# Third output product moved ahead of the first chunk's matrices, and residual additions on GpSimd from copies by ScalarE, in a hybrid RWKV-7 and dilated-attention trunk

### Which function is being tuned?

```
def rwkv7_time_mix(x, v_first, norm_g, mu, w_r, w_k, w_v, w0, w1, w2, a0, a1, a2,
                   g1, g2, k_k, k_a, r_k, lnx_g, lnx_b, w_o, v_mix):
    h = rms_norm(x, norm_g)
    dx = jnp.pad(h, ((0, 0), (1, 0), (0, 0)))[:, :-1] - h
    xr, xw, xk, xv, xa, xg = (h + dx * mu[i] for i in range(6))
    r = xr @ w_r
    k = xk @ w_k
    v = xv @ w_v
    ...
    o = wkv7_scan(rh, decay, kh, vh, -kk, kk * ah)    # state update token by token, per head of 64
    ...                                               # head norm, bonus, gate g
    y = (o + bonus.reshape(Bn, Sn, Dn)) * g.astype(f32)
    return y.astype(x.dtype) @ w_o, v_first

    # in the layer:  x = x + y @ w_o
```

### What was edited?

Piece 2 of the output product moves ahead of the matrices of chunk 0; piece 3 alone stays between the chunks, and its bank is 1 in place of 0. VectorE's four residual additions in each of the groups 1 to 3 go. ScalarE copies each piece from PSUM into one of two SBUF buffers (`product`), pieces 0 to 2 ahead of its own copies of chunk 0's matrices and piece 3 ahead of those of chunk 1, and GpSimd adds the copy into x, all four ahead of its masking of the matrices. The additions of the last group's output stay on VectorE. Waits that stood for VectorE's addition now stand for ScalarE's copy. Left out below is only that one start-up semaphore got another name.

```diff
--- before.py
+++ after.py
@@ -108,6 +108,7 @@
         onec = sb("onec", [P, P])
         mhalf = sb("mhalf", [P, 16])
         small = sb("small", [P, 64])
+        product = sb("product", [P, 2, 512])
         xv_hi_ = ctx.enter_context(nc.sbuf_tensor("xv_hi", [P, KT * T], F32R))
         ring = raws.enter_context(nc.sbuf_tensor("ring", [P, 6144], F32))
         raws.close()
@@ -232,7 +233,7 @@
         mix_lo = wmix_low[:, :, :].rearrange("p a d -> p (a d)").rearrange("p (i n) -> p i n", i=4)
         rw_hi, kw_hi, ow_hi = x_hi[:, 2, :], w_hi[:, 0, :], w_hi[:, 1, :]
         HALVES = (slice(0, KT * T // 2), slice(KT * T // 2, KT * T))
-        WO_BANKS, WO_LAST = (0, 1, 7, 0), (0, 1, 5, 7)
+        WO_BANKS, WO_LAST = (0, 1, 7, 1), (0, 1, 5, 7)
         EARLY = 2
         MB, MK = (3, 4), (2, 5)
 
@@ -599,7 +600,7 @@
                 for r in tiles:
                     for j in halves_:
                         if r == 1 and j == 1 and it < NGRP:
-                            pe.wait_ge(S("dve_xadd"), it * 4 - 3)
+                            pe.wait_ge(S("act_wo"), it * 4 - 2)
                         o = bank[(WO_BANKS if it < NGRP else WO_LAST)[2 * r + j]]
                         for n in range(2):
                             cut = slice(j * 512, (j + 1) * 512)
@@ -681,11 +682,12 @@
                     values([early - 1])
                     pe.wait_ge(S("act_sa"), it + 1)
                     product_o(it, [0])
+                    product_o(it, [1], halves_=[0])
                 pe.wait_ge(S("dve_scaled"), it + 1)
                 for c in range(2):
                     if c == 1:
                         if behind:
-                            product_o(it, [1])
+                            product_o(it, [1], halves_=[1])
                         else:
                             values([early - 1])
                     for banks, src, read in ((MB, bP, "dve_mats"), (MK, kP, "act_mats")):
@@ -715,7 +717,7 @@
                         if n == 0:
                             pe.wait_ge(S("dve_rkr"), it + 1)
                             if behind:
-                                pe.wait_ge(S("dve_xadd"), it * 4)
+                                pe.wait_ge(S("act_wo"), it * 4)
                             mm(bank[7], halves, rkr.rearrange("p n t -> p (n t)")).then_inc(S("pe_bonus"), 1)
                         mm(bank[5][:, n * T:(n + 1) * T], g2s[:, 0, n * P:(n + 1) * P], tg[:, 0, :], True, False)
                         m = mm(bank[5][:, n * T:(n + 1) * T], g2s[:, 1, n * P:(n + 1) * P], tg[:, 1, :], False, True)
@@ -740,8 +742,8 @@
                 for l in range(1, LEVELS - 1):
                     for q in range(2):
                         pe.wait_ge(S("dve_T"), it * 10 + 2 * l + q - 1)
-                        if l == 1 and q == 0 and behind:
-                            pe.wait_ge(S("dve_xadd"), it * 4)
+                        if l == 1 and behind:
+                            pe.wait_ge(S("act_wo"), it * 4 if q else it * 4 - 3)
                         for u in range(4 * q, 4 * q + 4):
                             for hb in BLK:
                                 m = mm(bank[q][hb, u % 4 * HD:(u % 4 + 1) * HD], M[hb, u, 0, hb], Tc[hb, u, :])
@@ -1104,7 +1106,7 @@
                 for j in halves_:
                     i = 2 * r + j
                     if stage == 0:
-                        act.wait_ge(S("dve_xadd"), 4 * NGRP - 4 + i + 1)
+                        act.wait_ge(S("dve_xadd"), i + 1)
                     elif stage == 1:
                         act.wait_ge(S("dve_ffn"), JOIN_TURNS.index((r, j)) + 1)
                     else:
@@ -1205,7 +1207,16 @@
                     decays()
                 if not behind:
                     act.wait_ge(S("pool_zeros"), 2)
+                def copy_output(i):
+                    act.wait_ge(S("pe_wo"), it * 4 + (i - 3))
+                    if it > 1 or i > 1:
+                        act.wait_ge(S("pool_xadd"), it * 4 + (i - 5))
+                    A(product[:, i % 2, :], bank[WO_BANKS[i]], ACT.Copy).then_inc(S("act_wo"), 1)
+
                 for c in range(2):
+                    if behind:
+                        for i in ((0, 1, 2), (3,))[c]:
+                            copy_output(i)
                     for h in range(2):
                         act.wait_ge(S("pe_mats"), it * 8 + (4 * c + h + 3))
                         A(M[:, 4 * c + h:4 * c + 4:2, 2:4, :], bank[MK[h]].rearrange("p (u m t) -> p u m t", u=2, m=2), ACT.Copy).then_inc(S("act_mats"), 1)
@@ -1646,11 +1657,11 @@
                 step(m)
                 tt(y, y, bo, ALU.add).then_inc(S("dve_y"), 1)
 
-            def add_output(it, quarters=range(4)):
-                for i in quarters:
-                    dve.wait_ge(S("pe_wo"), it * 4 + (i - 3))
-                    xv_ = x[:, i // 2, (i % 2) * 512:(i % 2 + 1) * 512]
-                    tt(xv_, bank[(WO_BANKS if it < NGRP else WO_LAST)[i]], xv_, ALU.add).then_inc(S("dve_xadd"), 1)
+            def add_last_output(i):
+                dve.wait_ge(S("pe_wo"), NGRP * 4 + (i - 3))
+                dve.wait_ge(S("pool_xadd"), 4 * NGRP - 4)
+                xv_ = x[:, i // 2, (i % 2) * 512:(i % 2 + 1) * 512]
+                tt(xv_, bank[WO_LAST[i]], xv_, ALU.add).then_inc(S("dve_xadd"), 1)
 
             def group(it, behind=True, ahead=True):
 
@@ -1776,8 +1787,6 @@
                 if not behind:
                     q.mark(dve.tensor_copy(pl[:, :, :], par[:, two, lg:lg + 2]))
                     low_half("xk", 1)
-                if behind:
-                    add_output(it, [0, 1])
                 def turn_blocks(h):
                     dve.transpose(Tc[:, 4 * h:4 * h + 4, :].rearrange("p u t -> p (u t)"),
                                   Uc[:, 4 * h:4 * h + 4, :].rearrange("p u t -> p (u t)")).then_inc(S("dve_T"), 1)
@@ -1797,8 +1806,6 @@
                     m.then_inc(S("dve_U"), 1)
                     dve.wait_ge(S("dve_U"), it * 12 + c + 1)
                     turn_blocks(c)
-                    if behind and c == 0:
-                        add_output(it, [2, 3])
                     if not behind and c == 0:
                         dve.wait_ge(S("act_x_hi"), 2)
                         dve.wait_ge(S("pe_r"), 1)
@@ -1864,8 +1871,8 @@
                 low_part(wpj[:, u % 2, 1, :], rawh[u % RAWS], wpj[:, u % 2, 0, :], "dve_w_lo")
 
             gate_output(NGRP, 0)
-            norm_output(NGRP, 1, lambda: add_output(NGRP, [0]))
-            add_output(NGRP, [1])
+            norm_output(NGRP, 1, lambda: add_last_output(0))
+            add_last_output(1)
             gate_output(NGRP, 1)
 
             def add_out(i):
@@ -1890,9 +1897,9 @@
 
                 if layer == 0:
                     half_norm(0, 0, 1, 16)
-                    add_output(NGRP, [2])
+                    add_last_output(2)
                     rows_lo(0)
-                    add_output(NGRP, [3])
+                    add_last_output(3)
                     half_norm(0, 1, 1, 16)
                     rows_lo(1)
                     gu_lo(1, 1, base)
@@ -2092,6 +2099,10 @@
             pool.wait_ge(s_const, 16)
             pool.tensor_copy(Uc, eye2).then_inc(S("pool_eye"), 1)
             for it in range(NGRP):
+                for i in range(4 if it > 0 else 0):
+                    pool.wait_ge(S("act_wo"), it * 4 + (i - 3))
+                    rows_, cols_ = i // 2, slice(i % 2 * 512, (i % 2 + 1) * 512)
+                    pool.tensor_tensor(x[:, rows_, cols_], product[:, i % 2, :], x[:, rows_, cols_], ALU.add).then_inc(S("pool_xadd"), 1)
                 for h in range(2):
                     us = slice(4 * h, 4 * h + 4)
                     pool.wait_ge(S("act_mats"), it * 4 + 2 * h + 2)
...
```

More of the change, by code:

```diff
@@ L1517, in _ @@
             dve.wait_ge(S("dve_ones"), 1)
-            dve.memset(mhalf[:, :], -0.5).then_inc(S("dve_mhalf"), 1)
+            dve.memset(mhalf[:, :], -0.5).then_inc(S("dve_ones"), 1)
             for hp in (slice(LG - P, HD), slice(HD, P)):
@@ L2073, in _ @@
         def _(pool):
-            pool.wait_ge(S("dve_mhalf"), 1)
+            pool.wait_ge(S("dve_ones"), 2)
             def root(dst, src, n):
```

### Where does the old version spend its time?

One profiled execution on the slowest core, in us unless ns is written; L12 is line 12 of the kernel. 1 busy time (PEld: TensorE's weight loads), 2 busy tenths in 40 slices (PEclk: granted clock), 3 DMA queues, 4 the chain that ended last, 5 costly groups with the idle time before them and its releaser, 6 DMA issues.

```text
span 939.8 us, 18277 instructions
## 1 busy us (share of the span) xinstructions
PE 922.6 (98%) x7008; PEld 817.0 (87%) x7008; DVE 694.6 (74%) x1286; ACT 489.6 (52%) x786; POOL 102.3 (11%) x78
## 2 busy tenths in 40 slices
PE   9999999999999999999999999999999999999998
PEld 7779789798879888888899999999998798888887
DVE  7888887878656766666697889888878666666665
ACT  4543444334334544445467777777677454455442
POOL 0111100101011000000031133213221000000000
PEclk9999999999999999999999999999999999999999
DMA  9321212201516676666369545544554256676661
GB/s 289 134 65 46 90 59 90 94 11 53 152 45 182 188 209 183 186 200 206 106 207 296 152 134 160 155 144 139 165 157 113 70 145 194 197 201 182 194 181 46
DMA packets 195242, 136.77 MB, mean 146 GB/s; under 512 B 7390, under 2 KB 186078, under 8 KB 195052
## 3 DMA queue, kind: packets, MB, share of 16 engines
q1 hardware_dynamic: 194748, 135.18, 48.3%
q10 hardware_dynamic: 432, 0.72, 0.2%
HBM read 134.83 MB, written 1.05 MB: 145 GB/s over the span
## 4 chain that ended last, share of the span: by engine, by line
PE 88%; DVE 7%; ACT 2%; issue 1%; DMA 1%; POOL 0%; SPq 0%; DVEq 0%; ACTq 0%
PE bank L487 50%; PE wide L487 34%; DVE work L1475 3%; DVE work L1782 1%; ACT work L1088 1%; DMA rows<-in_rows 1%; PE wide L1031 1%; PE bank L1031 1%; ACT L1088 1%; DVE work L1478 1%; DVE x L1475 1%; PE wide L1008 0%; PE bank L1008 0%; ACT Vs L1088 0%; PE bank L510 0%
## 5 line engine op out<-in xcount | busy, mean ns | idle before, releaser
L487 PE MATMUL bank<-wpj,hkq 128*128 128x384 f32 x1152 | 215.3, 340 | 1.5 <-ACT Vs L1088 0.4
L487 PEld LDWEIGHTS bank<-wpj,hkq 128*128 128x128 f32 x1152 | 197.3, 188 | 6.1 <-issue 4.2
L487 PE MATMUL wide<-hsp,wsp 128*128 128x256 f32 (+2 forms) x1120 | 196.2, 328 | 0.0
L487 PEld LDWEIGHTS wide<-hsp,wsp 128*128 128x128 f32 x1120 | 172.4, 190 | 22.5 <-DVE hsp L1475 0.6
L1475 DVE TENSOR_TENSOR wsp<-ring,wsp 128x1024 fp32r<-128x1024 f32 (+1 forms) x88 | 150.7, 1752 | 4.2 <-ACT wsp L1088 4.2
L1088 ACT ACTIVATE wsp<-ring 128x1024 fp32r<-128x1024 f32 (+1 forms) x88 | 130.5, 1485 | 21.7 <-PE wide L487 11.8
L1088 ACT ACTIVATE rows<-wide 128x256 f32<-128x256 f32 x66 | 25.3, 384 | 151.2 <-PE wide L487 151.2
L2077 POOL TENSOR_TENSOR gsm<-gsm,mhalf 128x6 f32<-128x6 f32 (+1 forms) x40 | 74.3, 1876 | 263.9 <-DVE gsm L1995 173.9
L487 PE MATMUL bank<-wsp,asp 128*128 128x512 f32 x396 | 98.2, 392 | 0.0
L1475 DVE TENSOR_TENSOR wpj<-ring,wpj 128x1536 fp32r<-128x1536 f32 x48 | 84.1, 1753 | 17.0 <-ACT wpj L1088 17.0
L487 PEld LDWEIGHTS bank<-wsp,asp 128*128 128x128 f32 x396 | 71.7, 189 | 13.2
(11 more groups left out here) (287 smaller groups left out, 1366.1 us busy)
## 6 DMA issues: line engine op xcount, KB each, us to landing
ring<-in_f_w_gu SPq DMA_DIRECT2D x88, 512.0 KB, 5.9
ring<-in_w_kv SPq DMA_DIRECT2D x96, 256.0 KB, 3.4
ring<-in_f_w_down SPq DMA_DIRECT2D x44, 512.0 KB, 3.7
ring<-in_b_w_q SPq DMA_DIRECT2D x48, 256.0 KB, 3.4
wmix<-in_a_w_k SPq DMA_DIRECT2D x4, 1024.0 KB, 5.3
wmix<-in_a_w_r SPq DMA_DIRECT2D x4, 1024.0 KB, 5.6
wmix<-in_a_w_v SPq DMA_DIRECT2D x4, 1024.0 KB, 5.2
wmix<-in_a_w_o SPq DMA_DIRECT2D x4, 1024.0 KB, 5.3
```

The costliest lines, as they stand in the source:

```text
L487: return pe.matmul(o, a, b, start=start, stop=stop)
```

### How fast was the old version?

| what | value |
|---|---|
| time, median of 3 runs | 940.07 us (939.35 to 941.81) |
| the profiled execution's own time | 941.57 us |
| its span | 939.8 us |
| granted TensorE clock, mean | 0.998 |
| PE busy | 922.6 us (98%) |
| DVE busy | 694.6 us (74%) |
| ACT busy | 489.6 us (52%) |
| POOL busy | 102.3 us (11%) |
| chain that ended last | PE 88%, DVE 7%, ACT 2%, issue 1%, DMA 1% |

### Faster or slower?

New time over old: 1.0067, so slower.

The changed kernel takes 946.9 us (median of 4 runs, 946.23 to 947.5) beside 940.94 us for the kernel before in the same comparison: ratio 1.0067, 95% interval 1.0052 to 1.0083. It is slower by about 6 us; the prediction was 937.4.

The account below looks back on a forecast made before the run. TensorE was taken to set the time where the change acts, with 0.87 us idle per group; filling it in three groups gives 940.1 - 2.6 = 937.4 us, range 936.2 to 939.6.

Parts of the forecast that it names:

- The hole in TensorE: TensorE idles 0.87 us per group before chunk 0's matrices; piece 2 can fill it, gaining 3 x 0.87 = 2.6 us.
- That ScalarE's copies cost nothing: ScalarE's copies of the pieces from PSUM fall where ScalarE is mostly idle; no time was charged for them.
- The length of an addition on GpSimd: A GpSimd addition of 512 elements takes at most 1.6 us, by proportion to 192 elements in 0.6 us.
- That the additions cost nothing beside VectorE: GpSimd's additions got no term in the forecast sum; their slowing VectorE on SBUF appeared only as the way to slower.
- That the masks are harmless because their result is needed late: GpSimd's masks behind its additions are needed only at the last levels; no time was charged for them.
- The sum: Filled idle time in three groups, 3 x 0.87 = 2.6 us, taken from 940.1 gives 937.4 us.
- The rival that the prediction named: Two GpSimd additions per group stretch VectorE's path by half their length: 1.6 us lost, 942.2 us; slower by more: 0.11.

### Why was the prediction wrong?

The prediction took GpSimd's additions, and the masks of the matrices that it makes behind them, as free for VectorE, and that step failed: its sum had no term for them, and the runs show 2.66 us per group on TensorE's path. The main cause of the slowdown: in each of groups 1 to 3 GpSimd's additions and masks ran at the same moment as VectorE operations whose operands are all in SBUF, these waited, and TensorE waited for them. With the additions held back until VectorE's scaled operands were written, the masks until its copies of chunk 1 were done, and nothing else altered, the kernel took 938.28 us in place of 946.9 us (0.9977 of the kernel before in place of 1.0067).

Point by point:

- **The hole in TensorE, 0.87 us per group, and that the third piece of the output product (piece 2) fills it: right.** With both collisions removed, TensorE reaches the second half of the first level of the inverse 12.84 us after VectorE starts to write y_lo, the low part of the group's y, against 13.71 before the change (group 2): 0.87 us earlier. Chunk 0's matrices start 0.54 us later and chunk 1's 0.87 us earlier, as forecast. The forecast for this part, 3 x 0.87 = 2.6 us, is within what was measured there (938.28 us at a ratio of 0.9977, 0.9966 to 0.9988, so a gain of 1.1 to 3.2 us).
- **That ScalarE's copies cost nothing: right.** With the copies and the new order kept and only GpSimd's additions left out, the kernel took 937.58 us (a ratio of 0.9974), and TensorE waited in neither place.
- **The length of an addition on GpSimd, at most 1.6 us: right as a bound.** It takes 1.27 us alone, and 1.37 to 1.71 us while VectorE competes.
- **That the additions cost nothing beside VectorE: wrong.** VectorE's last two scaled operands, which TensorE awaits for chunk 0's matrices, went from 0.68 us each to 1.78 and 1.75, 2.2 us more in all. The third piece covers some 0.5 us of that; chunk 0's matrices came 6.82 - 5.18 = 1.64 us later, counted from the same write of y_lo, than in the kernel with the additions left out. With the additions alone held back until the scaled operands were written, the kernel took 941.46 us.
- **That the masks are harmless because their result is needed late: wrong.** When their result is needed was read rightly: held back until VectorE's pair of predicated copies of chunk 1 was done, they ended later still, and TensorE did not wait for them. But the masks do harm by when they run. GpSimd works in order: the first mask's input was there at 171.55, but it started at 173.93, behind the fourth addition. So both masks landed on that pair of copies, which went from 0.93 to 2.08 us. With the masks alone held back until this pair was done, the second half of the first level was reached 15.49 - 14.47 = 1.02 us earlier, and the kernel took 943.41 us.
- **The sum.** Per group the filled hole, the scaled operands and the pair of copies make -0.87 + 1.64 + 1.02 = +1.79 us, and 3 x 1.79 = 5.4 us; the traces of one group show 15.49 - 13.71 = 1.78, and the medians 946.9 - 940.9 = 6.0. The interval of the ratio, 4.9 to 7.8 us, holds the sum.
- **The rival that the prediction named had the right mechanism, but only half of the places, and it was sized too small.** It let GpSimd's additions stretch VectorE by 1.6 us per group and put that at 942.2 us, about 2 us slower; it did not count the masks. For slower by more than 0.3%, which is what came, the prediction gave 0.11. VectorE was stretched by 2.2 + 1.15 us per group, of which 2.66 us reached TensorE.

The evidence was in the trace of the kernel before, in group 0, which the change does not touch. VectorE and GpSimd there:

```profile
51.96 1.68 DVE L1796 COPY_PREDICATED work<-cst,work 64x256 f32<-64x256 int32 x2
...
52.16 1.18 POOL L2098 TENSOR_SCALAR_AFFINE_SELECT work<-work 128x1024 f32<-128x1024 f32 x1 [2.57 <-ACT work L1088]
```

The same pair that takes 0.93 us in group 2 takes 1.68 us here, with a mask starting 0.2 us into it: its first copy takes 0.45 us, and its second, which starts 0.26 us after the mask, 1.22. In groups 1 to 3 the pair escaped only because the mask of chunk 1 started just after the second copy (173.50 after 173.33 in group 2). A reader who compares the durations of one shape across groups finds this, and with it a price: the VectorE operation that starts second waits for about the rest of the GpSimd operation, here 0.77 us with 0.91 of the mask left.

Which VectorE operations were hit fits a rule that the Trainium skill states ("SBUF — State Buffer", section "Who interferes with whom"): a VectorE instruction with two SBUF inputs contends with a GpSimd instruction that reads SBUF, one with at most one SBUF input (and outside the 2-port modes of VectorE) does not, and the order of issue decides which of the two waits. The traces agree: scaled operands and the predicated copy from SBUF went from 0.68 to 1.78 and from 0.93 to 2.08 us, while the predicated copy from PSUM took 1.36 us beside the additions, as without them. By that rule the old additions were safe, since VectorE read one operand of them from PSUM. The trace before agrees here too: one of them started at 169.27 beside a mask (168.59 to 169.81) and took 0.65 us, no longer than the others.

Moving the third piece alone, with VectorE keeping its additions, took 940.42 us, a ratio of 1.0001 (0.9992 to 1.0011): no gain. VectorE's additions between the chunks, off the path in the old order, then delayed the pair of copies into the mask (1.68 us), and TensorE lost 0.90 us there. So the new order is no gain by itself: the 0.87 us was kept only where the pair and the mask missed each other. The additions on GpSimd without the new order were not tried.

### What carries over to other kernels?

Before work is given to GpSimd, list the VectorE operations that will run at that moment and ask whether they take all their operands from SBUF and whether another engine waits for them; a low busy share of GpSimd says nothing on this. Twelve additions of 1.27 us each cost about 5 us (3 x 1.64) where they fell on such operations, and nothing measurable where a wait kept them and the masks off: a ratio of 0.9977 with them, 0.9974 with them left out. New work at the head of an in-order queue also moves what stands behind it: look at what the moved operations will now run beside, not only at when their results are needed.

### What did the runs show of the hardware?

- Where GpSimd and VectorE compete, the operation that starts second waits for about the rest of the other, in both shapes seen here. A scaled operand of 0.68 us lost 1.10 us with 1.22 us of an addition left; a predicated copy of 0.45 us lost 0.77 us with 0.92 us of a mask left. GpSimd's first three additions lost too: 4.71 us in all beside 3.76 when they were held until the scaled operands were done.
- ScalarE's copies took 0.60 us each whether or not GpSimd's additions ran at the time.
- TensorE's granted clock fell once in the execution with the order alone, from 2.4 to 1.2 GHz, after it had been busy for 5.89 of 6.00 us. In the trace before it was as busy there (5.94 of 6.00 us) and stayed at 2.4 GHz, so what made it fall stays open. The windows of TensorE with the order alone (busy us, matmuls, granted clock, DMA share and GB/s):

```profile
130.00:136.00 6.00, 5.89 (x80) 1.00 0.01 3
136.00:138.00 2.00, 1.91 (x19) 0.86 0.00 0
138.00:140.00 2.00, 2.00 (x11) 0.50 0.00 0
```

  The same 28 matmuls took 4.99 us there on the chain of work that ended last, 3.46 in the trace before: 1.5 us, as much as the effects looked for. That is why the traces are compared here by distances inside one group and not by whole spans.
